# A two-layer hybrid diffusion backbone: moving modulation blocks, GDN's norms and the MoE gather to other places in TensorE's order

### What does this kernel compute?

```python
for layer in range(2):
    m_lat = silu(c) @ w_mod[layer] + b_mod[layer]        # modulation: 1024 x 6144, for two conditioning rows
    m_ctx = silu(c_ctx) @ w_mod[layer] + b_mod[layer]
    a = modulate(rmsnorm(h), shift1, scale1)             # shift, scale and gate come out of m_lat, m_ctx
    p = a @ w_in[layer]                                  # input projection, split into three mixers
    gla  = gated linear attention (4 heads, chunks of 64, both directions)
    gdn  = gated DeltaNet: q, k = l2norm(silu(conv(q, k)));  per chunk solve (I + A) X = rhs; both directions
    attn = softmax attention, 8 query heads, 2 key heads, norm and rotary on q, k
    h = h + gate1 * (concat(gla, gdn, attn) @ w_out[layer])
    a = modulate(rmsnorm(h), shift2, scale2)
    if layer == 0: h = h + gate2 * ((silu(a @ w_g) * (a @ w_u)) @ w_down)          # 2816 wide
    else:                                                                          # latent tokens only
        for e in range(8):                               # top 2 of 8 experts per token
            h = h + gate2 * combine[:, e] * ((silu(a @ w_g[e]) * (a @ w_u[e])) @ w_down[e])
```

### What does the change do?

Three things. (1) The gather for the next expert, until now one piece before the down products, goes in eight pieces among down products 8 to 15; the activations are turned in pairs of supers with whole transposes; and super 5, which had six units filled up to eight matmuls per k, now has four of full and four of half width. (2) GDN's q and k norms on ScalarE run after projection block 9 instead of after the last one, and the multiplications and transposes that follow them (`gdn_keys`) come ahead of the attention's own. (3) The attention keeps two of four modulation blocks, one of them ahead of everything; GDN has three before its first unit, and three more inside it, one each ahead of level 4, 5 and 6.

```diff
 def moe_rounds(sb):
-    units = [(4 * sb + u // SG, u % SG) for u in range(12 if sb < SUPERS - 1 else 6)]
-    while len(units) % 4:
-        units.append(units[len(units) - 6])
-    return [units[i:i + 4] for i in range(0, len(units), 4)]
+    units = [(4 * sb + u // SG, u % SG, 0) for u in range(12 if sb < SUPERS - 1 else 4)]
+    rounds = [units[i:i + 4] for i in range(0, len(units), 4)]
+    if sb == SUPERS - 1:
+        rounds.append([(FC - 1, g, part) for g in (1, 2) for part in range(2)])
+    return rounds
+
+def moe_width(sb, r):
+    return P // 2 if sb == SUPERS - 1 and r == 1 else P
...
-MOD_PLACES = {"attention": (0, 4, 8, 6, 5), "gdn": (0, 8, 12, 0, 2), "gla": (1, 0, 4, 0, 2)}
+MOD_PLACES = {"attention": (0, 4, 6, 0, 5), "gdn": (0, 6, 9, 0, 2), "gdn2": (0, 9, 12, 4, 6), "gla": (1, 0, 4, 0, 2)}
...
             def attention(layer):                                    # TensorE
+                early_modulation(layer, "attention", slice(0, 1))
+                gdn_keys(layer)
                 for i in range(TILES):
                     if i == 2:
-                        early_modulation(layer, "attention")
+                        early_modulation(layer, "attention", slice(1, 2))
...
-                        pe.wait_ge(*G.emptied(2 + i % 2))
+                        pe.wait_ge(*G.emptied(6 + i % 2))
...
                 early_end(layer, "attention")
-                gdn_keys(layer)
...
                     if (kind, d, i) == ("first", 0, 0):              # gdn, TensorE
-                        early_modulation(layer, "gdn")
+                        early_modulation(layer, "gdn", slice(0, 3))
                         early_end(layer, "gdn")
+                    if (kind, d, i) == ("Y", 0, 0) and k >= 4:
+                        early_modulation(layer, "gdn2", slice(k - 4, k - 3))
+                    if (kind, d, i, k) == ("dTU", 0, 0, LEVELS):
+                        early_end(layer, "gdn2")
...
-                            for j, (f, g) in enumerate(units):       # gate_up
-                                out = ps[banks[r // 2]][32 * j:32 * j + 32, o:o + 256]
+                            w = moe_width(sb, r)
+                            for j, (f, g, part) in enumerate(units):
+                                out = ps[banks[r // 2]][32 * j:32 * j + 32, o:o + 2 * w]
...
                 for r in range(len(moe_rounds(sb))):                 # transposed
+                    if moe_width(sb, r) == P:
+                        mm = pe.transpose(ps[bank][:, P * r:P * r + P], mact[:, 3 * sb + r, :], ident)
...
-                    if sb >= 1:                                      # expert, TensorE
+                    if sb in (2, 4):
+                        transposed(sb - 2)
                         transposed(sb - 1)
+                for bank in (6, 7):
+                    pe.wait_ge(*G.emptied(bank))
                 if after is not None:
                     pe.wait_ge(S["gm"], G.now("gm"))
-                    gather(after)
-                for bank in (6, 7):
-                    pe.wait_ge(*G.emptied(bank))
                 for f in range(FC):
                     s = block_in()
-                    if f == 10:
+                    if after is not None and 8 <= f < 8 + KD:
+                        gather(after, f - 8, f - 7)
+                    if f == 4:
+                        transposed(SUPERS - 2)
                         transposed(SUPERS - 1)
...
                     if n == CONVD_AFTER:                             # projections, ScalarE
                         convolved(layer)
+                    if n == SUMS_AFTER:
+                        qk_norms(layer)
+                        silus()
...
+            def qk_norms(layer):
                 logs()
                 for c, bank in zip(QK_ORDER, QK_BANKS):
                     sc.wait_ge(S["qk_ss_psum"], G.next("qk_ss_psum"))
                     t0 = STREAM * conv_from(layer, c)
                     act_(crn[:, c, t0:], ps[bank][:, t0:], ACT.Ln, bias=eps)
                     act_(crn[:, c, t0:], crn[:, c, t0:], ACT.Exp, scale=-0.5)
...
                 chunk_factors()                                      # projections, VectorE
+                gdn_keys(layer)
```

More of the change, by code:

```diff
@@ L581, in modulation_end, with early_modulation @@
                 G.filled(bank, "mod")
-            def early_modulation(layer, place, part=slice(0, 4)):
+            def early_modulation(layer, place, part=slice(0, 6)):
                 ahead, first, last, pair, bank = MOD_PLACES[place]
@@ L705, in attention @@
                     if layer == 0 or i >= 2:
-                        pe.wait_ge(*G.emptied(2 + i % 2))
+                        pe.wait_ge(*G.emptied(6 + i % 2))
                         for hh in range(4):
                             q = att[:, i, 2 * hh:2 * hh + 2, :]
-                            mm = pe.transpose(ps[2 + i % 2][:, P * hh:P * hh + P], q, ident)
+                            mm = pe.transpose(ps[6 + i % 2][:, P * hh:P * hh + P], q, ident)
                         mm.then_inc(S["qT_psum"], 1)
-                        G.filled(2 + i % 2, "qT")
+                        G.filled(6 + i % 2, "qT")
                     pe.wait_ge(*G.emptied(4))
@@ L1124, in scatter_tables, with gather @@
                     G.filled(bank, "tables")
-            def gather(places):
-                for hf in range(2):
-                    bank = 5 - hf
-                    pe.wait_ge(*G.emptied(bank))
[L1131 to L1142, removed]
+            def gather(places, first=0, last=KD):
+                for k in range(first, last):
+                    bank, q = 5 - k // 4, k % 4
+                    if q == 0:
+                        pe.wait_ge(*G.emptied(bank))
+                    for tile in range(2):
+                        for j in range(4):
+                            o = P * k + 32 * j
+                            mm = pe.matmul(ps[bank][32 * j:32 * j + 32, SLOTS * q:SLOTS * q + SLOTS],
+                                           btok[:, tile, o:o + 32], places[:, tile, :],
+                                           start=(tile == 0), stop=(tile == 1), skip_group_check=True)
+                            if q == 0 and tile == 0 and j == 0:
+                                pay_all(mm)
+                    if q == 3:
+                        mm.then_inc(S["xe_psum"], 1)
+                        G.filled(bank, "xe")
             def scatter(places, e=None):
@@ L1177, in gate_up @@
                             o = 256 * (r % 2)
-                            for j, (f, g) in enumerate(units):
-                                out = ps[banks[r // 2]][32 * j:32 * j + 32, o:o + 256]
+                            w = moe_width(sb, r)
+                            for j, (f, g, part) in enumerate(units):
+                                out = ps[banks[r // 2]][32 * j:32 * j + 32, o:o + 2 * w]
                                 x = xe[:, k, 32 * g:32 * g + 32]
-                                c0 = (WIDE if not last else 256) * kk + P * (f - 4 * sb)
+                                c0 = (WIDE if not last else 256) * kk + P * (f - 4 * sb) + w * part
                                 first = k == 0 and r % 2 == 0
                                 if s[1] == s[0] + 1:
-                                    mm = pe.matmul(out, x, ring[:, s[0]:s[0] + 2, c0:c0 + P], start=first,
+                                    mm = pe.matmul(out, x, ring[:, s[0]:s[0] + 2, c0:c0 + w], start=first,
                                                    stop=(k == KD - 1), skip_group_check=True)
@@ L1189, in gate_up @@
                                     for u in range(2):
-                                        mm = pe.matmul(ps[banks[r // 2]][32 * j:32 * j + 32, o + P * u:o + P * u + P],
-                                                       x, ring[:, s[u], c0:c0 + P], start=(first and u == 0),
+                                        mm = pe.matmul(ps[banks[r // 2]][32 * j:32 * j + 32, o + w * u:o + w * u + w],
+                                                       x, ring[:, s[u], c0:c0 + w], start=(first and u == 0),
                                                        stop=(k == KD - 1), skip_group_check=True)
@@ L1204, in transposed @@
             def transposed(sb):
-                rounds = moe_rounds(sb)
                 pe.wait_ge(S["mgu_act"], G.at("mgu_act", acts[sb]))
@@ L1209, in transposed @@
                 pe.wait_ge(*G.emptied(bank))
-                for r in range(len(rounds)):
+                for r in range(len(moe_rounds(sb))):
+                    if moe_width(sb, r) == P:
+                        mm = pe.transpose(ps[bank][:, P * r:P * r + P], mact[:, 3 * sb + r, :], ident)
+                        if r == 0:
+                            pay_all(mm)
+                        continue
                     for j in range(4):
[L1212 to L1215, removed]
+                        part = ident.rearrange("p (g h c) -> p g h c", g=2, h=2)[:, :, j // 2, :]
```

(54 more changed lines are left out.)

### Where does the old version spend its time?

How to read it: one execution, slowest core, us unless ns; L and a number is a source line. 1 busy time by engine, 2 the same in 40 slices (tenths; PEclk the granted TensorE clock), 3 DMA queues, 4 the chain that set the end, 5 groups by cost and what they waited for, 6 DMA issues and landing times.

```text
span 2176.5 us, 57529 instructions
## 1 busy us (share of the span) xinstructions
PE 2061.2 (95%) x26586; PEld 1466.3 (67%) x26586; DVE 454.4 (21%) x1055; ACT 401.4 (18%) x914; POOL 159.5 (7%) x234
## 2 busy tenths in 40 slices
PE   6999889899999999999988898999999999999997
PEld 2565459744444444444755787899987989999896
DVE  1155436511000000001544354200000000001010
ACT  3014433312000000002144232540000100000000
POOL 0002036110000000000011440000000000000000
PEclk8999889989999999999988899899999999999999
DMA  9221440062222222222342502599999999999995
GB/s 350 78 69 58 155 156 4 23 173 70 77 75 73 76 76 77 77 77 58 97 144 97 130 4 79 208 348 368 355 364 338 372 347 346 374 353 365 336 371 208
DMA packets 216213, 402.98 MB, mean 185 GB/s; under 512 B 12192, under 2 KB 82848, under 8 KB 215840
## 3 DMA queue, kind: packets, MB, share of 16 engines
q1 hardware_dynamic: 215968, 399.23, 53.3%
HBM read 398.13 MB, written 1.05 MB: 183 GB/s over the span
## 4 chain that ended last, share of the span: by engine, by line
PE 90%; DMA 3%; ACT 2%; DVE 2%; issue 2%; POOL 0%; SPq 0%; DVEq 0%; POOLq 0%; ACTq 0%
PE ps L1184 20%; PE ps L1046 14%; PE ps L1241 11%; PE ps L624 7%; PE ps L1065 7%; PE ps L620 4%; PE ps L1005 4%; PE ps L559 2%; DMA ring<-in_w_mod 2%; PE ps L819 2%; PE ps L1190 2%; PE ps L837 2%; PE ps L830 1%; PE ps L1212 1%; PE ps L575 1%
## 5 line engine op out<-in xcount | busy, mean ns | idle before, releaser
L1184 PE MATMUL ps<-ring,arena 128*32 128x256 f32 x7936 | 445.4, 379 | 0.1
L1184 PEld LDWEIGHTS ps<-ring,arena 128*32 128x32 f32 x7936 | 379.7, 110 | 46.2 <-issue 3.7
L1046 PE MATMUL ps<-aT,ring 128*128 128x512 f32 x704 | 305.1, 596 | 3.4 <-ACT aT L1352 3.4
L1046 PEld LDWEIGHTS ps<-aT,ring 128*128 128x128 f32 x704 | 134.8, 192 | 173.7 <-issue 173.2
L1241 PE MATMUL ps<-ring,arena 128*32 128x256 f32 x4224 | 232.5, 379 | 0.0
L1241 PEld LDWEIGHTS ps<-ring,arena 128*32 128x32 f32 x4224 | 207.5, 110 | 18.8
L624 PE MATMUL ps<-aT,ring 128*128 128x512 f32 (+1 forms) x448 | 172.6, 545 | 5.6 <-ACT aT L1352 5.6
L1065 PE MATMUL ps<-arena,ring 128*128 128x512 f32 x352 | 151.3, 592 | 1.6 <-DVE arena L2087 1.6
L2068 DVE SCALAR_TENSOR_TENSOR hT<-ps,mcol,hT 128x256 f32<-128x256 f32 x104 | 43.6, 478 | 515.8 <-PE ps L1155 314.5
L624 PEld LDWEIGHTS ps<-aT,ring 128*128 128x128 f32 x448 | 86.4, 195 | 89.1 <-issue 81.4
L1065 PEld LDWEIGHTS ps<-arena,ring 128*128 128x128 f32 x352 | 66.8, 190 | 86.1 <-issue 83.7
(11 more groups left out here) (248 smaller groups left out, 2016.7 us busy)
## 6 DMA issues: line engine op xcount, KB each, us to landing
ring<-in_moe_gu SPq DMA_DIRECT2D x352, 512.0 KB, 6.4
ring<-in_moe_down SPq DMA_DIRECT2D x176, 512.0 KB, 6.1
ring<-in_w_mod SPq DMA_DIRECT2D x96, 512.0 KB, 7.1
ring<-in_w_in SPq DMA_DIRECT2D x44, 512.0 KB, 3.7
ring<-in_ffn_gu SPq DMA_DIRECT2D x44, 512.0 KB, 3.5
ring<-in_ffn_down SPq DMA_DIRECT2D x22, 512.0 KB, 3.5
ring<-in_w_out SPq DMA_DIRECT2D x8, 512.0 KB, 12.3
ring<-in_w_out SPq DMA_DIRECT2D x16, 256.0 KB, 11.2
```

The costliest lines, as they stand in the source:

```text
L1046: mm = pe.matmul(ps[banks[2 * u + x]][:, :], w[:, k4, P * x:P * x + P], aT[:, k, :], start=(k == 0), stop=(k == KD - 1))
L1184: mm = pe.matmul(out, x, ring[:, s[0]:s[0] + 2, c0:c0 + P], start=first, stop=(k == KD - 1), skip_group_check=True)
```

### How fast was the old version?

| | before |
|---|---|
| median of the timed runs | 2171.98 us (2171.23 to 2181.84) |
| the profiled execution | 2178.24 us, span 2176.5 us |
| PE busy | 2061.2 us (95%), 26586 matmul records |
| ScalarE, VectorE, GpSimd busy | 401.4, 454.4, 159.5 us |
| bytes over the queues | 402.98 MB, mean 185 GB/s |
| 230 to 240 us: granted clock, DMA share | 0.50, 1.05 |
| 1130 to 1140 us: granted clock, DMA share | 0.67, 0.94 |
| 1400 to 2100 us (MoE): PE busy, DMA | 97.77 to 99.97 of each 100 us, 350 to 359 GB/s |
| TensorE's waits for w_mod blocks | 30.0 us in 11 waits, the longest 10.1 us |
| TensorE's waits for the norms' Exp (L1419) | 9.1 us in 3 waits |

### Did it help?

Run time went down by 3.0%.

The changed kernel takes 2105.95 us (2100.57 to 2113.38) against 2171.61 us before: the ratio is 0.9698, 95% interval 0.9672 to 0.9725. That is 66 us faster, where 50 were forecast; the time stands at the very edge of the forecast range of 2106 to 2144 us. The four executions of the changed kernel lie 13 us apart.

What follows compares the result with a forecast made beforehand. TensorE was taken to pace MoE, busy over 98%, with DMA at 0.98 perhaps holding back part of the gain. Gains of 34 + 6 + 17 = 57 us at most were taken as 50: 2122 us, range 2106 to 2144.

Steps and rivals of the forecast that it cites:

- 21 us left of 38 in this stretch, 17 gained a layer: Projections to attention scores: two blocks stay, 5.8 + 5.6 + 3.8 = 15 us plus leftover waits; gains 34 us over both layers.
- leftover waits: Between projections and attention scores: an allowance of 6 us on top of 15 us of work.
- GDN gains 3 us a layer: At GDN's start: six blocks cost 17.4 us where four took 21.8; about 3 us a layer, 6 in all.
- loads would catch up while the first levels run: In GDN: loads catch up during levels 2 and 3, with six blocks costing 17.4 us.
- MoE gains 17 us, 7 of them held back by transfers: In MoE: TensorE paces; narrower matmuls gain 13 us, the spread gather 4; DMA at 0.98 may hold back part.
- the forecast of 1.6: MoE's last gate-up group: half of 64 matmuls become half as wide, saving 1.6 us per expert, 13 in all.
- full transposes cost what four narrow ones cost: In MoE: full transposes cost what four narrow ones side by side cost.
- The rival ending: MoE, bound by transfers, gains nothing; three blocks inside GDN's levels delay it, clock 0.50; slower by over 0.5%: chance 0.02.
- 34, 17 and 6 with 7 taken off: Gains of 34 us ahead of the scores, 17 in MoE, 6 in GDN: 57 at most, taken as 50.

### Why was the prediction right in direction and too small?

**The main cause: the stretch between the projections and the attention's scores, in both layers, lost its idle time, its half clock and two of its four modulation blocks.** It fell from 39.4 to 12.0 us in layer 0 and from 38.7 to 12.3 us in layer 1, together 53.8 us. GDN, which took the blocks over, became 17.3 us longer, so the two together gained 36.5 of the 65 us between the two profiles. MoE brought the other 27.8. In layer 0's stretch TensorE was idle for 11.5 us at a mean granted clock of 0.62 before, and for 0.6 us at 1.00 after.

Putting parts back shows of what the stretch is made. With two modulation blocks a layer put back into it (2121.3 us), it grew by 9.8 and 13.0 us, with waits for w_mod of 2.35 and 3.36 us. With GDN's norms put back behind the last projection block (2130.1 us), it grew by 7.1 and 7.9 us, of which 5.18 us in layer 0 are the key transposes' wait for the normed keys. With both back (2126.0 us) it took 30.7 and 26.9 us; the 8.7 and 11.8 us that were still missing to the kernel before are the new order, a block first and then the key transposes ahead of the queries, with what goes with it on the other engines.

**Predicted: 21 us left of 38 in this stretch, 17 gained a layer. The mechanism was right, the term was too small.** Of the 21 us, 5.6 stood for the query and key transposes of the attention, 3.8 for the other key transposes and 6 for leftover waits. The two prices of transposes come from rows at a granted clock of 0.50. At 1.00 the sixteen key transposes take 2.2 us and the others 2.6, and the waits that are left are 0.6 us in layer 0 and 1.7 in layer 1. A price read while the clock was down was used for a stretch that the change itself brings to the full clock. The granted clock was 0.50 from 210 to 216 us before the change, behind a wait of 3.13 us for ScalarE, and again from 230 to 240 us, behind waits of 2.62 and 1.57 us for w_mod; after the change it was 1.00 all through the stretch. The Trainium skill (TensorE: Matmul & The Clock Gate, "What's actually happening") says that "the default state is throttled, and activity releases the throttle". The traces agree.

**Predicted: GDN gains 3 us a layer, as six blocks cost 17.4 us where four cost 21.8. Wrong in sign.** GDN lost 6.2 us in layer 0 and 11.1 in layer 1. With four blocks instead of six it took 122.7 and 121.5 us, so the two extra blocks cost 7.0 and 11.0. The step that failed is that loads would catch up while the first levels run, for free. In layer 0 the three blocks in a row took 16.4 us by themselves, with a wait of 3.5 us for w_mod (2.3 in layer 1), and the three inside the levels another 10.0 us, 1.2 of it a wait: 26.4 us, not 17.4. Those inside are added work there, since TensorE had little idle time in the levels. The sizes carry a doubt: in the trace with only MoE put back, whose GDN is the same, GDN took 126.0 and 130.4 us instead of 129.7 and 132.5. The sign does not, as in all five traces with six blocks GDN took 126.0 us or more in layer 0 and 130.4 or more in layer 1, and in all three with four blocks 123.5 or less. Against six blocks in a row (134.4 and 132.1 us) the placement inside the levels is worth some microseconds in layer 0 and nothing in layer 1. There TensorE is idle without a releaser for 5.0 us behind the first X matmul instead of 1.7, and busy for 73.0 us instead of 69.2 with the same work, at a mean granted clock of 0.94 instead of 1.00.

**Predicted: MoE gains 17 us, 7 of them held back by transfers. Right in kind, and the main reason why the forecast was too small.** MoE took 761.2 us instead of 789.0, and with all of its part undone 788.7. TensorE paced it, and the transfers had room: they went from 356 to 372 GB/s and no matmul waited for one. The short super's group shrank by 1.7 us per expert (6.9 to 5.2), close to the forecast of 1.6. The step that failed is "full transposes cost what four narrow ones cost": a whole float32 transpose takes 0.135 us (six in 0.81), four narrow matmuls side by side 0.22 (six such groups in 1.31). With the narrow ones put back alone (2128.6 us) MoE took 782.7 us, 21.5 more, of which 12.0 us are longer busy time and 9.5 new idle time. The Trainium skill (TensorE: Matmul & The Clock Gate, "Terms") lists a transpose mode on trn2 that is four times faster for float32. The trace agrees in direction only: one record where four narrow matmuls leave eight, and 1.6 times less time than they take.

**The rival ending, that transfers already bind MoE because their share is 0.98, and that blocks inside GDN's levels delay it at the half clock.** The first half did not come true. A share of 0.98 stood beside dips to 223 GB/s in the slices of the trace before, and 1.01 was reached after the change with TensorE still not waiting. The second half came true in part: GDN became longer, but the blocks inside the levels of layer 0 ran at the full clock (1.06 us for eight records), and so did the attention's.

The three terms, 53.8 + 27.8 - 17.3 = 64.3 us, make up the difference of 65 us; the forecast of 50 had 34, 17 and 6 with 7 taken off. The misses partly cancelled: the stretch and MoE brought 31 us more than their terms, and GDN 23 less. For the stretch and GDN together 40 us were forecast and 36.5 measured, which is luck and not a good price. MoE, with 10 left of its 17 in the forecast and 27.8 measured, is 17.8 us off, which is more than the 16 us by which the whole forecast was short.

### What carries over to other kernels?

When a change removes waits in a stretch that runs at the half clock, price the work that stays at the full clock. A filler block that is moved has to be paid where it goes: the stretch gained 53.8 us, and 17.3 of them were lost again in GDN. Before placing such a block, ask what it will wait for and whether there is idle time to fill. One block ahead of the key transposes and one behind them ran without a wait for loads, three in a row outran a ring of eleven slots. In a long phase paced by TensorE, count records: with the narrow turns back, idle time grew by 9.5 us beside the 12.0 us of longer busy time.

### What did the runs show of the hardware?

- A granted clock of 0.50 followed a wait for loads of a few microseconds and stayed for the next matmuls: with two blocks put back ahead of layer 1's scores, the same eight records took 1.06 us before a wait of 3.36 us and 1.94 after it, at 0.50.
- TensorE stood idle without a releaser for 3.1 and 4.0 us inside groups of equal small matmuls in layer 1's GDN. The longest such time in each of the four kernels with blocks inside the levels was 4.0 to 6.5 us, in the four without them 1.5 to 4.1 us. These idle times go with the loading of instructions. The queue that brings instructions moves them in packets of 16 KB, 206 of them after the change. Leaving out four places in each kernel where the same idle time of 0.9 to 1.5 us always stands (the first decay matmul of each layer, the first gather, the last scatter), the eight traces have 37 idle times of more than 0.7 us without a releaser, and every one of them ends 1.1 to 1.7 us after such a packet has landed. Of the 213 waits of more than 0.7 us that another engine or a load ended, only 16 do.
- While the long ones occurred, the queue was loading w_out or had just done so. Its transfers took 10 to 12 us to land where those of w_mod took 5:

```profile
ring<-in_w_out SPq DMA_DIRECT2D x4, 512.0 KB, 11.2
ring<-in_w_out SPq DMA_DIRECT2D x8, 256.0 KB, 10.5
ring<-in_w_mod SPq DMA_DIRECT2D x2, 512.0 KB, 5.1
```

- In the same stretch (1165 to 1197 us of the changed kernel) the queue of instructions moved only 3 packets, which took 1.3 to 1.6 us each where the median is 1.06. That these stood behind the weight transfers, and so came late, is only argued: no run took the w_out loads away from there. The same holds for the 11 us of idle time with narrow turns in MoE, at a DMA share of 0.99.
